# Moving convolution operations away from a mask stage, and rounded copies from VectorE to ScalarE, in a hybrid attention and convolution layer

## The edit

Every second piece of the second half of x gets its rounded part from ScalarE, by a second activation from PSUM, and no copy on VectorE. Of the convolution operations, four more are issued at step 0, two fewer at step 7, four fewer at step 9, four fewer at step 10 (behind the wait for the masks of block 6), four more at step 11 (behind the wait for the masks of block 7), and step 12, which issues what is left, has two more.

```diff
@@ modulate (ScalarE)
                 half = idx // KT
-                if idx < KT:
+                if idx < KT or idx % 2 == 0:
                     act.activation(h[:, 0, k, half * HALF:(half + 1) * HALF], tr[:, idx % 2, :], ACT.Identity,
                                    scale=modA[:, k:k + 1], bias=modB[:, k:k + 1]).then_inc(a_hr, 1)
@@ split_h (VectorE)
-                if idx >= KT:
+                if idx >= KT and idx % 2:
                     link(dve.tensor_copy(h[:, 0, k, sl], h32[:, idx % 2, :]))
@@ the steps of VectorE
                 if n == 0:
-                    conv(5)
+                    conv(9)
@@
                 if n == 10:
-                    conv(12)
+                    conv(8)
                 if n == 11:
-                    conv(11)
+                    conv(15)
                     channel_sum(1)
@@
                     if n == 7:
                         weights_lo(14)
-                        conv(4)
+                        conv(2)
@@
-                if n in (1, 8, 9):
-                    conv({1: 3, 8: 4, 9: 4}[n])
+                if n in (1, 8):
+                    conv({1: 3, 8: 4}[n])
```

## The computation

```python
h = _rms_norm(x, norm_w[l]) * (1.0 + scale[:, None, :]) + shift[:, None, :]
proj = h @ w_in[l]
q, k, v, gate_a, u, gate_b = jnp.split(proj, splits, axis=-1)
q = _apply_rope(_rms_norm(q, q_norm_w[l]), cos, sin)
k = _apply_rope(_rms_norm(k, k_norm_w[l]), cos, sin)
y_a = _sliding_window_sink_attention(q, k, v, sinks[l]) * jax.nn.silu(gate_a)
# _conformer_conv: a * sigmoid(g), causal depthwise convolution of 31 taps,
# LayerNorm over the channels, silu
y_b = _conformer_conv(u, conv_w[l], conv_b[l], ln_w[l], ln_b[l]) * jax.nn.silu(gate_b)
y = jnp.concatenate([y_a, y_b], axis=-1) @ w_out[l]
x = x + gate[:, None, :] * y
```

## Baseline

| what | value |
|---|---|
| time, median of 3 runs | 427.06 us (427.05 to 427.63) |
| the profiled execution: its own time, and its span | 427.99 us, 426.2 us |
| TensorE (PE) busy | 402.5 us, 94% |
| VectorE (DVE) busy | 337.7 us, 79% |
| ScalarE (ACT) busy | 212.4 us |
| GpSimd (POOL) busy | 113.4 us |
| VectorE busy from 83 to 105, 105 to 130, 130 to 150 us | 21.89, 24.83, 19.69 us |
| VectorE busy from 279 to 305 us | 25.47 of 26 us |
| one convolution operation on the chain of work that ended last | 0.66 or 0.67 us |
| one rounded copy on VectorE | 0.43 us |
| TensorE's waits for GpSimd's masks (L739 for L483) | 2.2 us, 2 times |
| TensorE's wait for VectorE at step 7 (L692 for L1432), at step 11 (L573 for L1466) | 0.7 us, 0.8 us |
| granted clock of TensorE | 1.00 of full speed in every stretch looked at |

### Profiler output for the unedited kernel

One profiled execution on the slowest core, in us unless ns is written; L12 is line 12 of the kernel. 1 busy time (PEld: TensorE's weight loads), 2 busy tenths in 40 slices (PEclk: granted clock), 3 DMA queues, 4 the chain that ended last, 5 costly groups with the idle time before them and its releaser, 6 DMA issues.

```text
span 426.2 us, 5891 instructions
## 1 busy us (share of the span) xinstructions
PE 402.5 (94%) x2090; PEld 323.7 (76%) x2090; DVE 337.7 (79%) x562; ACT 212.4 (50%) x488; POOL 113.4 (27%) x150
## 2 busy tenths in 40 slices
PE   0799999999999999999999999899999999999996
PEld 0477778888888887877776776678788888888886
DVE  1889769799999989999989999799987895222222
ACT  3677774023310268779788988414265883100000
POOL 1400050002502444335423609973031005100000
PEclk9999999999999999999999999999999999999999
DMA  7999641817920000022021857994646059941111
GB/s 267 358 321 344 256 146 28 279 38 168 250 45 2 6 7 8 7 77 80 0 60 40 153 87 108 153 96 84 113 89 111 2 202 273 256 107 49 51 49 49
DMA packets 54326, 51.39 MB, mean 121 GB/s; under 512 B 19271, under 2 KB 49275, under 8 KB 54298
## 3 DMA queue, kind: packets, MB, share of 16 engines
q1 hardware_dynamic: 38256, 41.50, 30.8%
q0 software_dynamic: 15904, 9.44, 16.8%
q10 hardware_dynamic: 138, 0.09, 0.1%
HBM read 46.82 MB, written 4.19 MB: 120 GB/s over the span
## 4 chain that ended last, share of the span: by engine, by line
PE 52%; DVE 23%; POOL 6%; ACT 3%; issue 3%; DMA 1%; DVEq 0%; ACTq 0%; POOLq 0%
PE pm L783 4%; PE pm L573 4%; PE pm L784 4%; PE pm L785 4%; PE pm L575 4%; PE pm L574 4%; PE pm L852 4%; PE pm L851 4%; PE pm L853 4%; DVE cacc L1333 3%; PE tr L852 3%; PE tr L851 3%; PE tr L853 3%; POOL wts L440 2%; PE ps L708 2%
## 5 line engine op out<-in xcount | busy, mean ns | idle before, releaser
L573 PE MATMUL pm<-h,wts 128*128 128x512 f32 x200 | 79.8, 399 | 0.8 <-DVE gb L1466 0.8
L575 PE MATMUL pm<-h,wts 128*128 128x512 f32 x200 | 77.9, 390 | 0.0
L574 PE MATMUL pm<-h,wts 128*128 128x512 f32 x200 | 77.9, 390 | 0.0
L927 ACT ACTIVATE wts<-raw 128x1024 fp32r<-128x1024 f32 x30 | 31.2, 1051 | 35.2 <-PE pm L575 11.0
L573 PEld LDWEIGHTS pm<-h,wts 128*128 128x128 f32 x200 | 37.5, 188 | 11.1 <-issue 2.4
L783 PE MATMUL pm<-wts,h 128*128 128x256 f32 (+1 forms) x128 | 45.1, 352 | 0.1
L575 PEld LDWEIGHTS pm<-h,wts 128*128 128x128 f32 x200 | 37.5, 188 | 8.0
L574 PEld LDWEIGHTS pm<-h,wts 128*128 128x128 f32 x200 | 37.6, 188 | 7.5 <-issue 0.2
L784 PE MATMUL pm<-wts,h 128*128 128x256 f32 (+1 forms) x128 | 43.1, 337 | 0.0
L785 PE MATMUL pm<-wts,h 128*128 128x256 f32 (+1 forms) x128 | 43.1, 337 | 0.0
L440 POOL DMA_DIRECT2D wts<-in_w_in x22 | 28.8, 2699 | 50.6 <-ACT wts L929 50.6
(11 more groups left out here) (221 smaller groups left out, 925.6 us busy)
## 6 DMA issues: line engine op xcount, KB each, us to landing
slab<-in_w_ada SPq DMA_DIRECT2D x16, 512.0 KB, 8.0
raw<-in_w_in SPq DMA_DIRECT2D x14, 512.0 KB, 5.5
xs<-in_x SPq DMA_DIRECT2D x8, 512.0 KB, 10.0
raw<-in_w_ada SPq DMA_DIRECT2D x8, 512.0 KB, 4.3
xr<-in_x SPq DMA_DIRECT2D x8, 512.0 KB, 5.2
out<-xr SPq DMA_DIRECT2D x15, 256.0 KB, 2.0
wts<-in_w_in POOLq DMA_DIRECT2D x6, 512.0 KB, 8.0
raw<-in_w_in SPq DMA_DIRECT2D x8, 256.0 KB, 7.5
```

The lines of the kernel that those rows point to most:

```text
L573: pe.matmul(out, hi_w, hi_x, start=first, stop=False)
L574: pe.matmul(out, lo_w, hi_x, start=False, stop=False)
L575: return pe.matmul(out, hi_w, lo_x, start=False, stop=last)
L927: act.activation(whalf(i, 0), src, ACT.Copy).then_inc(a_hi, 1)
```

## On the chip

The edit cost 0.86% of the run time.

The changed kernel takes 430.81 us (median of 6 runs, 430.56 to 432.33), the kernel before beside it 427.40 us (427.05 to 428.15): a ratio of 1.0086, 95% interval 1.0071 to 1.0100, so it is slower. The profiled executions span 429.0 and 426.2 us.

A forecast was written before the change was run, and what follows sets the result against it. The prediction took TensorE to bound the kernel (402.5 of 426.2 us busy). It summed 2.05 at step 0, less 0.7 at step 7, plus 1.2 at the channel mean to 2.5 us slower: 429.4 us, range 426.9 to 430.7.

The forecast's parts named there:

- The copies that go to ScalarE are worth nothing: Loop over x's second half: four copies of 0.43 us leave VectorE, but the last tile ends when it did; no gain.
- A stall of about 1.8 us at step 0, 2.05 in all: First rotary products: four added operations, 2.65 us, against 0.87 us of slack stall TensorE; 2.05 us with the rotary scale.
- 0.7 us back at step 7: Step 7, two convolution operations fewer: 0.7 us of TensorE's waiting should vanish.
- The gains at the masks: TensorE's 0.83 and 1.39 us waits for GpSimd vanish; the 2.88 us mask falls to about 0.6 us.
- Taken back behind the mask, the mean 1.2 us later: Behind the second mask: six operations net, 4.0 us, against 2.9 us gained; last channel sum 1.2 us later, gates delay TensorE.
- its other outcome: Whole kernel: only the gains at the masks remain, 425.2 us; chance of faster 0.18.
- The strongest way to the other side: Before step 0: freed copies let VectorE arrive 1.7 us earlier; with room for late sums, 425.2 us; chance of faster 0.18.

## Review

### Why the prediction was right in its direction and too small

The main cause of the 3.4 us: VectorE was already nearly as late as TensorE allowed, at the first rotary products (0.87 us of slack) and at the last channel sum (0.06 us), and the change gave it more to do ahead of both: four operations ahead of the first, and six net between the masks of block 7, the second wait for masks, and the last sum. The four operations added at step 0 by themselves cost 2.0 us (429.41 us against 427.44, with four operations fewer late in step 11 and the rest as before). The moves away from the masks by themselves made the kernel 3.7 us slower by the median (2.5 us in the one execution that was traced), though the waits at the masks vanish. With six of the operations behind the second mask cut to almost nothing, the whole change came down from 430.81 to 428.09 us. The parts do not add up to the whole (0.5 for the copies, 2.0 and 3.7 are 6.2 us): by themselves the moves at the masks put eight operations behind the second mask and not six. No run has the move at step 7 alone.

The moved operations had also filled VectorE's time ahead of the masks. The program makes VectorE wait for them, and in the traces VectorE's listed waits from 254 to 280 us, for the masks and for ScalarE's part of the gates, grow from 3.4 to 6.2 us. The longest, before (2.81 us) and after (3.57 us):

```profile
274.64 0.75 DVE L1353 SCALAR_TENSOR_TENSOR z<-z,cws 128x512 f32<-128x512 f32 x1 [2.81 <-POOL pcur L483]
272.94 0.75 DVE L1353 SCALAR_TENSOR_TENSOR z<-z,cws 128x512 f32<-128x512 f32 x1 [3.57 <-POOL pcur L483]
```

What the masks gained, VectorE lost: it stood still while they ran, with the moved work still to do behind them.

The two profiled executions reached the loop over x's second half at different times, 59.27 us before and 58.73 after, with nothing changed ahead of it; so the milestones are compared from there. Each row is a start in the timeline, and the last column is the delay of the changed kernel counted from the loop's first transposes.

| what starts | before, us | after, us | delay, us |
|---|---|---|---|
| first transposes of the loop (TensorE) | 59.27 | 58.73 | 0 |
| first operation behind the loop (VectorE) | 69.74 | 69.73 | 0.53 |
| first transposes of the attention (TensorE) | 140.94 | 142.67 | 2.27 |
| transposes of the last block, step 9 | 237.68 | 239.12 | 1.98 |
| values of block 7, behind the second mask | 274.66 | 273.66 | -0.46 |
| mean of the channels | 304.03 | 306.76 | 3.27 |
| end of the span | 426.2 | 429.0 | 3.34 |

Point by point:

- **"The copies that go to ScalarE are worth nothing": this step failed.** It held that each piece waits for TensorE's transposes, ScalarE idling 0.34 us for them, and that the last piece ends when it did. But that 0.34 us is all the idle time ScalarE had in a step of 1.13 us, and a second activation starts 0.68 us after the first (59.43 and 60.11). Two pieces now need three activations, about 2.04 us of 2.26, and in the same loop a tanh of 0.60 us has to go too. From the first to the last of these activations ScalarE was busy 6.61 of 8.67 us before, 2.06 us idle, and the four more take 2.72 us; it was then busy 8.92 of 9.19 us. ScalarE fell behind, the loads for three transposes waited for it by 0.41 us at the longest, and the loop took 11.0 us instead of 10.47. With the copies alone the loop also took 11.0 us, and with all else but the copies 10.47 us; no run issues the two activations in the other order. So 0.5 us was missing from the sum; the time with the copies alone, 0.5 us up by the medians with an interval that touches zero (ratio 0.9998 to 1.0019), doesn't contradict it. The page "ScalarE: Activation LUTs" of the Trainium skill, section "What ACT_TABLE_LOAD costs", has an activation with immediate factors at 186 ns + 0.833 ns an element, 93 ns more for each factor read from memory, and 93 ns of overlap back to back; by that an estimate for 512 elements and two such factors is 0.80 us, 0.71 us apart, and the trace's 0.78 and 0.68 us agree.
- **A stall of about 1.8 us at step 0, 2.05 in all: right.** The wait is 1.70 us, and 1.69 us with the copies put back on VectorE. Of the 2.27 us by which the first transposes of the attention are late, 1.74 us are beyond the loop's 0.53.
- **0.7 us back at step 7: half of it.** The wait is 0.3 us now. VectorE had room after losing two operations there, but then waited 0.80 us for ScalarE's copy of the scores: another engine was next in line.

```profile
221.62 0.74 DVE L1432 COPY_PREDICATED sel<-later,ps 128x512 f32<-128x512 uint8 x1 [0.80 <-ACT sel L1079]
```

- **The gains at the masks: right.** Both waits vanish, the first mask of block 7 takes 0.72 us instead of 2.88, and between step 9 and the values of block 7 TensorE gained 1.98 + 0.46 = 2.44 us.
- **Taken back behind the mask, the mean 1.2 us later: right.** From step 9 to the mean the delay grew by 3.27 - 1.98 = 1.29 us. Two new waits for gates (1.06 and 0.87 us) and one for the last sum (1.38 us) took back the 2.44 us and more.

By the forecast's own terms: 2.05 - 0.7 + 1.2 = 2.5 us; as the traces have them: 0.53 + 1.74 - 0.29 + 1.29 = 3.27 us, and 0.07 us behind the mean. What was missing is 0.53 us for the copies and 0.41 at step 7, against 0.31 too much at step 0. That put the forecast 429.4 us and the top of its range, 430.7, below the measured 430.81, with another 0.3 us because the kernel before itself ran at 427.40 us beside the changed one and not at 427.06. Two of the forecast's own figures are off as well: 427.06 and 2.5 make 429.56 and not 429.4, and with only the 2.2 us at the masks gained its other outcome would be 424.9 and not 425.2 us. The strongest way to the other side, that the freed copies let VectorE reach step 0 earlier, is the opposite of what the loop did.

### What to carry to other kernels

Where two engines run almost without a gap, work moved out of a contended place has to land where its engine is ahead of the next one that needs it; count the slack at that consumer (0.87 us and 0.06 us here), not the idle time at the place that is left. A wait that is removed is only kept if the next wait of the same engine has as much room. If the engine stands still ahead of a wait while the moved work lies behind it, that time is lost to the later consumers. And an operation put on an engine that waits is free only up to that engine's idle time in the whole loop: 2.06 us of it did not take four activations, 2.72 us start to start.

### What the hardware showed that was not expected

One mask operation of GpSimd on 128 x 512 took 0.72 us (0.63 for the next group) with VectorE standing still, and 2.88 us while VectorE issued convolution operations back to back; it ended 0.5 us after the last of them (272.33 and 271.83 us). There it did not get its turn between two of those operations, though each takes only some 0.7 us. That is not always so: in the kernel before, the same mask one block earlier came through in 1.08 us beside operations of the same kind, and one of them took 1.12 us instead of 0.74.

```profile
255.36 1.08 POOL L477 TENSOR_SCALAR_AFFINE_SELECT pprev<-pcur 128x512 f32<-128x512 f32 x1 [11.18 <-ACT pcur L1042]
255.87 1.12 DVE L1333 SCALAR_TENSOR_TENSOR z<-z,cw 128x512 f32<-128x512 f32 x1
```

The Trainium skill's page "SBUF — State Buffer", section "SBUF: two separate sides", has GpSimd and VectorE share one pair of ports, held for a whole instruction by the one that starts first, VectorE among others when its instruction has two inputs in SBUF. That each was slower beside the other agrees with that rule; why the mask that took 2.88 us found no turn between VectorE's operations, it does not say, and no run here shows it.

TensorE loses more at a wait than the idle time it is listed with. From the matmul behind the gate wait of step 11 to the mean it took 304.03 - 278.70 = 25.33 us before, with no wait listed, and 306.76 - 277.33 = 29.43 us after, with 3.31 us of waits listed, which leaves 0.79 us. Most of that is in the rows around the waits; the first of these is from the kernel before, the others are from the changed one.

```profile
278.70 0.50 PE L573 MATMUL pm<-h,wts 128*128 128x512 f32 x1 [0.78 <-DVE gb L1466]
...
294.95 0.39 PE L575 MATMUL pm<-h,wts 128*128 128x512 f32 x1
296.20 0.50 PE L573 MATMUL pm<-h,wts 128*128 128x512 f32 x1 [0.87 <-DVE gb L1466]
296.55 0.40 PE L574 MATMUL pm<-h,wts 128*128 128x512 f32 x1
```

In a run of these matmuls one starts every 0.23 us, though each is listed at 0.39 us. A wait is listed from the end of the last one, so 0.16 us of the time lost is not in it, and the matmul behind the wait starts 0.35 us ahead of the next, 0.12 us more than usual. For the two gate waits (1.06 and 0.87 us) that makes 0.28 us each, and 0.16 us for the wait of the mean, at which the count ends: 0.72 of the 0.79 us.
